# ScalarE makes part of GpSimd's tap products, the channel norm starts four panels sooner, and attention steps are cut in between key tiles

### What does this kernel compute?

```python
def trunk_layer(x, pos, attend, sc_hist, cf_hist, ffn_hist, p):
    xn = rmsnorm(x, p['norm1_g'])
    proj = xn @ p['w_in']
    q, k, v, sc_b, sc_c, sc_h, cf_a, cf_gate, gate_pre = jnp.split(proj, IN_SPLITS, axis=-1)
    ...
    y_attn, new_k, new_v = attend(q, k, v, p['attn_sinks'])
    y_attn = y_attn @ p['w_attn_out']
    ...
    y_sc = (sc_b * sc_conv) @ p['w_sc_out']
    glu = cf_a * jax.nn.sigmoid(cf_gate)
    cf_conv, new_cf = causal_dwconv(glu, cf_hist, p['cf_conv_w'])      # 31 taps for each channel
    y_cf = jax.nn.silu(layernorm(cf_conv, p['cf_ln_g'], p['cf_ln_b'])) @ p['w_cf_out']
    g_attn, g_sc, g_cf = jnp.split(jax.nn.sigmoid(gate_pre + p['b_gate']), 3, axis=-1)
    x = x + (g_attn * y_attn + g_sc * y_sc + g_cf * y_cf) @ p['w_o']
    ...
```

### Which lines change?

Four things change, the first two in layer 0 alone. GpSimd now has six tiles of tap sums instead of five and VectorE two instead of three; ScalarE makes 106 of GpSimd's tap products (three or four a panel in the head, two a panel in `ga`/`wa`) in rings of 6 and 4 buffers, and GpSimd only adds those. The sum of tile 7 is built up by VectorE in a PSUM bank and copied home by ScalarE. The norm begins at panel `ws` 0 instead of `ws` 2, in both layers. The attention steps are spread over the short convolution's panels by key tiles, so that a panel may be cut in two.

```diff
--- before.py
+++ after.py
@@ -73,7 +73,7 @@
 
 
 GROUPS, UNITS = zip(*(attention_units(l) for l in range(DEPTH)))
-LN_FIRST = 5
+LN_FIRST = 1
 TAPS_UNTIL = LN_FIRST
 LN_EVENTS = {}
 for _j, _events in enumerate(((("sum", 0),), (("sq", 0), ("sq", 1)), (("sq", 2), ("sq", 3), ("sqsum", 0), ("sqsum", 1)),
@@ -98,8 +98,12 @@
 GLU_ORDER = (4, 7, 5, 0, 6, 1, 3, 2)
 SHORT_FIRST = 2
 GATHER_TO, GATHER_AFTER = (2, 4, 6, KT), (1, 3, 5, KT - 1)
-DVE_GROUPS = (((7,), (0,), (1,)), ((7,), (0,), (1,), (2,)))
-POOL_GROUPS = (((4,), (5,), (6,), (3,), (2,)), ((4,), (5,), (6,), (3,)))
+POOL_TILES = ((4, 5, 0, 6, 3, 2), (4, 5, 6, 3))
+DVE_TAPS = ((((7,), {"cg": 2, "ca": 2, "v": 2}), ((1,), {"sc": 1, "sh": 1, "ga": 1, "wa": 1})),
+            (((7, 0, 1, 2), {"cg": 2, "ca": 2, "k": 2, "v": 2, "q": 3, "sc": 2, "sh": 2, "sb": 2, "ga": 2, "wa": 2, "gs": 2, "ws": 2}),))
+TAP_BANKS = ({7: 3}, {})
+MADE_HEAD, MADE_TAIL = {"cg": 3, "ca": 3, "k": 4, "v": 4, "q": 3}, {"ga": 2, "wa": 2}
+MADE_EARLY, MADE_LATE, OWN_EVERY = 6, 4, 7
 FIRST_N = GLU_N[0]
 REST_AFTER = 4
 KEEP_BUSY = {(0, 0): 12, (0, 1): 8, (0, 2): 24, (1, 1): 24}
@@ -148,14 +152,18 @@
             if l == 0 and REST_AFTER <= i <= REST_AFTER + KT:
                 steps.append(("rest", l, i - REST_AFTER, None))
         steps.append(("values", l, None, None))
-        units = len(UNITS[l])
-        left, total = list(short), len(short) - SHORT_FIRST
+        left = list(short)
         for _ in range(SHORT_FIRST):
             panel(l, *left.pop(0))
-        for n in range(units + LAG + 1):
+        units, tiles, begun = len(UNITS[l]) + LAG + 1, KT * len(left), 0
+        for n in range(units):
             steps.append(("unit", l, n, None))
-            while left and (total - len(left)) * (units + LAG + 1) < total * (n + 1):
+            upto_tile = tiles * (n + 1) // units
+            while upto_tile - begun >= KT:
                 panel(l, *left.pop(0))
+                begun += KT
+            if upto_tile > begun:
+                steps.append(("part", l, *left[0], count[0], upto_tile - begun))
         for kind, m in tail:
             ends = (l, 2) if kind == "wo" else (l + 1, 1) if kind == f"d{THIRDS[-1][0]}" else None
             if ends and m:
@@ -272,9 +280,11 @@
     P = sb("probs", [128, LAG + 1, 392])
     PT = sb("probs_turned", [128, 3, 512])
     spare_hi = over(nc.sbuf_base - 4 * ((LAG + 1) * 392 + 3 * 512), "spare_hi", [128, KT, MAIN[0]], F32R)
+    tap_early = over(nc.sbuf_base - 4 * ((LAG + 1) * 392 + 3 * 512), "tap_early", [128, MADE_EARLY, MAIN[0]], F32)
     tmp = sb("tmp", [128, 6, 260])
     sq = sb("squares", [128, 2, XW[0]])
     nt = sb("normed", [128, 3, XW[0]])
+    tap_behind = over(nc.sbuf_base - 4 * 3 * XW[0], "tap_behind", [128, MADE_LATE, MAIN[0]], F32)
     q1room = over(nc.sbuf_base - 4 * 5 * XW[0], "q_kv1", [128, KT * MAIN[0]], F32)
     sq_part = nt[:, :, :].rearrange("p a n -> p (a n)")[:, SPAN * (KT + 1) + GATHERED + SHIFT:][:, 0:MAIN[0]]
     tapped = sb("tap_products", [128, 2, MAIN[0]])
@@ -412,24 +422,49 @@
         a = SEG_A - CF_H
         return ((0, a, 0), (CF_OUT[1] - SEG_B, SEG_B, a))
 
-    def taps(groups):
-
-        return [(m, k) for tiles in groups for k in range(CF_K) for m in tiles]
+    def taps(tiles):
+
+        return [(m, k) for m in tiles for k in range(CF_K)]
+
+    def made_products(l):
+
+        if l:
+            return {}
+        def slots(kinds, first):
+            return [s[4] for s in STEPS if s[0] == "panel" and s[1] == l and s[2] in kinds and s[4] >= first for _ in range(kinds[s[2]])]
+
+        todo = taps(POOL_TILES[l])
+        early, late = slots(MADE_HEAD, 2), slots(MADE_TAIL, 0)
+        ahead = [i for i in range(len(todo)) if i % OWN_EVERY and todo[i][1]][0:len(early)]
+        behind = [i for i in range(len(todo) - 1, -1, -1) if i % OWN_EVERY and todo[i][1]][0:len(late)][::-1]
+        made = {}
+        for at_slot, chosen, ring in ((early, ahead, MADE_EARLY), (late, behind, MADE_LATE)):
+            for j, (p, i) in enumerate(zip(at_slot, chosen)):
+                made[todo[i]] = (p, ring, j, todo[chosen[j - ring]] if j >= ring else None)
+        return made
+
+    def made_room(ring, j):
+
+        return (tap_early if ring == MADE_EARLY else tap_behind)[:, j % ring, :]
 
     def tapped_by(l, m):
-        return "tap_late" if any(m in tiles for tiles in POOL_GROUPS[l]) else "tap"
+        return "tap_late" if m in POOL_TILES[l] else "tap_home" if m in TAP_BANKS[l] else "tap"
+
+    def tap_sum(l, m):
+
+        return PS[:, TAP_BANKS[l][m], 0:CF_OUT[l]] if m in TAP_BANKS[l] else acc(l)[:, m, :]
 
     def tap_share(l):
 
-        of = ({"cg": 2, "ca": 2, "k": 2, "v": 2, "q": 0, "sc": 1, "sh": 1, "sb": 1, "ga": 2, "wa": 2, "gs": 2, "ws": 2},
-              {"cg": 2, "ca": 2, "k": 2, "v": 2, "q": 3, "sc": 2, "sh": 2, "sb": 2, "ga": 2, "wa": 2, "gs": 2, "ws": 2})[l]
-        panels = [s[4] for s in STEPS if s[0] == "panel" and s[1] == l and s[2] in of
-                  and not (s[2] in ("gs", "ws") and 2 * s[3] + (s[2] == "ws") >= TAPS_UNTIL)
-                  and not (s[2] in ("cg", "ca") and s[3] in GLU_ORDER[0:2])
-                  for _ in range(of[s[2]])]
-        todo, share = taps(DVE_GROUPS[l]), {}
-        for i, p in enumerate(panels):
-            share.setdefault(p, []).extend(todo[i * len(todo) // len(panels):(i + 1) * len(todo) // len(panels)])
+        share = {}
+        for tiles, kinds in DVE_TAPS[l]:
+            panels = [s[4] for s in STEPS if s[0] == "panel" and s[1] == l and s[2] in kinds
+                      and not (s[2] in ("gs", "ws") and 2 * s[3] + (s[2] == "ws") >= TAPS_UNTIL)
+                      and not (s[2] in ("cg", "ca") and s[3] in GLU_ORDER[0:2])
+                      for _ in range(kinds[s[2]])]
+            todo = taps(tiles)
+            for i, p in enumerate(panels):
+                share.setdefault(p, []).extend(todo[i * len(todo) // len(panels):(i + 1) * len(todo) // len(panels)])
         return share
 
     def lowered(p):
@@ -586,7 +621,7 @@
                 pool.dma_start(VP[:, 5, :], vcache[l, :, :]).then_inc(*up("vc_in", l, 16))
             if step == "values":
 
-                n, todo = CF_OUT[l], taps(POOL_GROUPS[l])
+                n, todo, made = CF_OUT[l], taps(POOL_TILES[l]), made_products(l)
                 for i, (m, k) in enumerate(todo):
                     if k == 0:
                         pool.wait_ge(*upto("glu_given", (l, m)))
@@ -594,6 +629,12 @@
                     w = col(l, "cfw", m * CF_K + k)
                     if k == 0:
                         GP.tensor_scalar(dst, src, w, 1.0, ALU.mult, ALU.mult).then_inc(*up("tap_late", (l, m, k)))
+                        continue
+                    if (m, k) in made:
+                        _, ring, j, _ = made[m, k]
+                        pool.wait_ge(*upto("tap_late", (l, m, k - 1)))
+                        pool.wait_ge(*upto("tap_made", (l, m, k)))
+                        GP.tensor_tensor(dst, dst, made_room(ring, j), ALU.add).then_inc(*up("tap_late", (l, m, k)))
                         continue
                     part = tapped[:, i % 2, 0:n]
                     if i >= 2:
@@ -647,16 +688,18 @@
             for i in range(KEEP_BUSY.get((l, a), 0)):
                 T.matmul(PS[:, B_TURN[0], 0:STREAM], ones, ident, start=True, stop=True)
 
+        done = 0
         for step, l, a, b, *rest in STEPS:
-            if step == "panel":
+            if step in ("panel", "part"):
                 p = rest[0]
                 c0, n, nk, src = operand(l, a)
-                if l == 0:
-                    pe.wait_ge(*upto(*lowered(p)))
-                else:
-                    pe.wait_ge(*upto(f"w_in{slot_of(p)}", p))
-                if p >= BANKS:
-                    pe.wait_ge(*upto(*used(p - BANKS)))
+                if done == 0:
+                    if l == 0:
+                        pe.wait_ge(*upto(*lowered(p)))
+                    else:
+                        pe.wait_ge(*upto(f"w_in{slot_of(p)}", p))
+                    if p >= BANKS:
+                        pe.wait_ge(*upto(*used(p - BANKS)))
                 out = PS[:, p % BANKS, 0:max(n, STREAM)]
                 if p == PANELS:
                     pe.wait_ge(*upto("pads", 1))
@@ -664,7 +707,8 @@
                     pe.wait_ge(*upto("rest_lo", KT - 1))
                 if l and a == "k":
                     pe.wait_ge(*upto("operand_kv", KT - 1))
-                for k in range(nk):
+                until = nk if step == "panel" else rest[1]
+                for k in range(done, until):
                     ch = slice(128 * k, 128 * k + 128)
                     x = slice(c0, c0 + n)
                     last = k == nk - 1
@@ -682,8 +726,10 @@
                     T.matmul(out, wh[:, p % WS, ch], hi[:, x], start=k == 0, stop=False)
                     T.matmul(out, wh[:, p % WS, ch], lo[:, x], start=False, stop=False)
```

(32 more changed lines are left out.)

### Where does the old version spend its time?

The page is one execution under the profiler, slowest core; times in us unless marked ns, Lnnn a source line. Parts: engine busy times, 40 slices in busy tenths (PEclk is TensorE's granted clock), DMA queues, the critical chain, the costliest instruction groups (busy, mean ns, idle before and its releaser), DMA issues.

```text
span 999.3 us, 19622 instructions; the slowest of 8 cores (992.0 to 999.3 us)
## 1 busy us (share of the span) xinstructions
PE 935.7 (94%) x7348; PEld 891.6 (89%) x7348; DVE 650.9 (65%) x1467; ACT 417.9 (42%) x935; POOL 403.8 (40%) x647
## 2 busy tenths in 40 slices
PE   5998888998998989999999999899999999999994
PEld 4997877775998989989999999899879999899994
DVE  5899965665899666668878688957744421243341
ACT  5542355665443584556556465100441061221130
POOL 1799999999996200110000001288885000000002
PEclk8999988999999999999999999999999999999998
DMA  8745542332456756635666665798768998889970
GB/s 244 214 131 140 156 127 85 100 95 81 134 159 162 156 164 185 178 120 158 175 199 174 204 172 158 243 281 263 227 191 187 295 325 278 254 260 307 287 246 14
DMA packets 53423, 188.08 MB, mean 188 GB/s; under 512 B 6980, under 2 KB 7311, under 8 KB 53253
## 3 DMA queue, kind: packets, MB, share of 16 engines
q1 hardware_dynamic: 51408, 183.38, 61.7%
q0 software_dynamic: 1760, 2.75, 1.0%
q10 hardware_dynamic: 160, 0.69, 0.3%
HBM read 185.86 MB, written 1.06 MB: 187 GB/s over the span
## 4 chain that ended last, share of the span: by engine, by line
PE 66%; DVE 24%; ACT 5%; issue 4%; DMA 1%; POOL 1%; SPq 0%; DVEq 0%; ACTq 0%; POOLq 0%
PE ps L675 29%; PE ps L682 11%; PE ps L684 10%; PE ps L683 10%; DVE w_lo L1035 7%; DVE acc_short L1043 4%; PE ps L782 3%; DVE normed L1063 1%; ACT w_hi L793 1%; DMA w_slots<-in_weights 1%; PE ps L758 1%; PE ps L769 1%; DVE tmp L1198 1%; DVE normed L1299 1%; DVE xn_hi_lo L1308 1%
## 5 line engine op out<-in xcount | busy, mean ns | idle before, releaser
L682 PE MATMUL ps<-xn_hi_lo,w_hi 128*128 128x258 f32 (+3 forms) x944 | 279.5, 296 | 9.1 <-DVE xn_hi_lo L1308 3.2
L684 PE MATMUL ps<-xn_hi_lo,w_lo 128*128 128x258 f32 (+3 forms) x944 | 274.8, 291 | 0.0
L683 PE MATMUL ps<-xn_hi_lo,w_hi 128*128 128x258 f32 (+3 forms) x944 | 274.0, 290 | 0.0
L1035 DVE TENSOR_TENSOR w_lo<-w_slots,w_hi 128x1024 fp32r<-128x1024 f32 (+1 forms) x174 | 214.4, 1233 | 32.9 <-ACT w_hi L793 32.5
L793 ACT ACTIVATE w_hi<-w_slots 128x1024 fp32r<-128x1024 f32 (+1 forms) x174 | 182.0, 1047 | 126.8 <-PE ps L684 105.7
L675 PE MATMUL ps<-xn_whole,w_slots 128*128 128x128 f32 (+2 forms) x1888 | 224.7, 279 | 2.9 <-DVE xn_whole L1291 1.8
L675 PEld LDWEIGHTS ps<-xn_whole,w_slots 128*128 128x128 f32 x1888 | 219.8, 193 | 6.9 <-issue 5.2
L682 PEld LDWEIGHTS ps<-xn_hi_lo,w_hi 128*128 128x128 f32 x944 | 182.2, 193 | 17.3 <-issue 10.8
L604 POOL TENSOR_TENSOR acc_short<-acc_short,tap_products 128x258 f32<-128x258 f32 (+1 forms) x270 | 176.3, 653 | 40.4 <-POOL tap_products L601 0.8
L683 PEld LDWEIGHTS ps<-xn_hi_lo,w_hi 128*128 128x128 f32 x944 | 183.2, 194 | 0.3
L684 PEld LDWEIGHTS ps<-xn_hi_lo,w_lo 128*128 128x128 f32 x944 | 182.6, 193 | 0.3
(11 more groups left out here) (174 smaller groups left out, 1207.9 us busy)
## 6 DMA issues: line engine op xcount, KB each, us to landing
w_slots<-in_weights SPq DMA_DIRECT2D x316, 512.0 KB, 4.7
w_slots<-in_weights SPq DMA_DIRECT2D x32, 448.0 KB, 4.4
x_layer<-in_xt SPq DMA_DIRECT2D x4, 448.0 KB, 7.5
vec<-in_vecs SPq DMA_DIRECT2D x1, 800.0 KB, 14.0
q_kv<-in_types ACTq DMA_DIRECT2D x1, 516.0 KB, 5.2
cos_sin<-in_trig POOLq DMA_DIRECT2D x1, 448.0 KB, 5.2
cos_sin<-in_trig POOLq DMA_DIRECT2D x1, 392.0 KB, 8.4
out_y<-x_layer POOLq DMA_DIRECT2D x8, 39.0 KB, 1.9
```

The lines of the kernel that those rows point to most:

```text
L682: T.matmul(out, wh[:, p % WS, ch], hi[:, x], start=k == 0, stop=False)
L683: T.matmul(out, wh[:, p % WS, ch], lo[:, x], start=False, stop=False)
L684: end = T.matmul(out, wl[:, p % WS, ch], hi[:, x], start=False, stop=last)
L1035: V.tensor_tensor(wl[:, p % WS, 0:w], raw[:, p % RAWS, 0:w], f(wh[:, p % WS, 0:w]), ALU.subtract).then_inc(*up("w_lo", p))
```

### How fast was the old version?

| what | value |
|---|---|
| time, median of 3 runs | 1000.6 us (999.35 to 1004.52) |
| profiled execution: time, and span of its slowest core | 1001.06 us, 999.3 us |
| busy in the span: TensorE, VectorE, ScalarE, GpSimd | 935.7, 650.9, 417.9, 403.8 us |
| spans of the 8 cores | 992.0 to 999.3 us |
| mean granted TensorE clock of the 8 cores | 0.973 to 0.988 |
| layer 0's norm begins on TensorE (first sum of the tap sums) | 322.5 us |
| layer 1's norm: last of TensorE's sums starts | 799.9 us |
| GpSimd's last tap addition in layer 1 starts | 762.2 us |
| layer 0, `q` panels: from one `w_lo` to the next | 3.48 us (100.67, 104.15, 107.62 us) |

### What was expected?

The prediction took layer 0 to be bound by TensorE, by its idle time and clock. Its terms, 8 + 3 + 2.5 + 1.5 = 15 us less, gave 986 us, with a range of 974 to 1001.

### Did it help?

Run time went down by 0.8%.

The changed kernel takes 993.78 us (median of 5 runs, 992.8 to 995.43) beside 1001.8 us before (the middle of 999.35, 1000.6, 1002.97 and 1004.52 us): a ratio of 0.992 with a 95% interval of 0.9905 to 0.9935. That is 8.0 us less, about half of the 15 us that were forecast.

A forecast was written before the change was run, and what follows sets the result against it.

The forecast's parts named there:

- The step that failed: the head: Layer 0 weights: VectorE gives up 31 taps; of TensorE's 4.0 us of waits for `w_lo`, 1.5 us gained.
- the strongest way to the other side: GpSimd slower than ScalarE's products, ring waits delay weights, half the attention gain lost: about 1007 us; slower given 0.11.
- Attention: Layer 0 attention: most of TensorE's 11.0 us of waits for ScalarE's probabilities close, about 8 us gained.
- clock term: Layer 0 attention: with fewer gaps TensorE's clock recovers part of what 0.94 costs, some 3 us.
- The norm: Norm four panels sooner: the 2.8 us that the first `wc` panels wait for its result go, 2.5 us counted.
- What VectorE gives up: Layer 0: 31 taps of 0.73 us, 23 us, leave VectorE, but TensorE gains only 1.5 us in waits for `w_lo`.
- GpSimd early enough for the norm: Layer 0: a sixth tile but 106 products of 0.84 us less, so GpSimd's sums end in time; no gain counted.
- Layer 1: Second layer gains nothing: its taps end long before its norm, and TensorE hardly idles there.
- its smallest term: Layer 0: 1.5 us from TensorE's waits for `w_lo`, as VectorE gives up 31 taps.

### Why was the prediction wrong?

The main cause of the outcome: the cut panels, the moved taps and the earlier norm gained 19.9 us from the first scores on, and a new queue between ScalarE and GpSimd in the head took 12.8 us of it. Neither the cut nor the rest gains alone. Cutting the panels between attention steps brings TensorE to the norm sooner, and without the moved taps it then waits for the tap sums. All the rest without the cut gains 8.5 us from the first scores on, but its products cost 13.2 us in the head. Medians, in us:

| | attention | behind it, to layer 1 | head to first scores | whole |
|---|---|---|---|---|
| before | 123.5 | 392.6 | 104.8 | spans 995.0 us beside the cut alone |
| cut alone | 116.2 | 405.0 | 104.1 | spans 999.0 us |
| all but the cut | 122.8 | 384.8 | 118.0 | ratio 1.0035 (1.001 to 1.0061) |
| the change | 110.2 | 386.0 | 117.6 | ratio 0.992 (0.9905 to 0.9935) |

The first two columns add up to 516.1 us before, 521.2 with the cut alone, 507.6 without the cut, 496.2 with both: the cut is worth 11.4 us with the moved taps, and costs 5.1 us without them. With the total of each core taken first, and the median then, it is 11.9 and 3.6 us.

Step by step:

- **The step that failed: the head.** It was counted as 1.5 us of gain, because VectorE gives up 31 taps and TensorE had waited only 4.0 us for its weights. It lost 12.8 us. The 74 tap products that ScalarE makes in the head pass through six buffers that GpSimd empties at 1.3 us each. The prediction had seen this imbalance, and priced it at 11 us, but kept it as the strongest way to the other side instead of putting it into the sum. A ring takes up a difference in pace only until it is full; with a difference that stays, the producer then runs at the consumer's pace: ScalarE waited 20.2 us, in 24 waits, for buffers. The copies of the turned values stand behind the products in ScalarE's program, so they were late too, and TensorE waited 8.4 us for them. Ten buffers instead of six, with the same work, brought the head from 117.6 to 112.7 us; leaving out the 24 products of the `q` panels brought it to 108.9, with 104.8 us before. How much of what is left then is ScalarE's extra work was not tried by itself.
- **Attention: right in the waits, its clock term read from one core.** 8 us from closed waits and 3 us from the clock were expected. The stretch became 13.3 us shorter, of which 1.8 us are five key tiles that the cut moved behind it. TensorE's waits for ScalarE's probabilities, ahead of its transposes, fell from 11.0 to 4.2 us, and a wait of 1.6 us ahead of the last products with the values is gone: 8.4 us together. For the clock the prediction read the slowest core, at 0.94. Four of the eight cores had run attention at 0.99 or 1.00 already, in 121.1 to 122.7 us beside a median of 123.5; they too came down to about 110 us, by some 12 us in which the clock had next to no part. On the slowest core (129.1 us at 0.93) it gave some 6 us more, an estimate from the 122.7 us of two cores at 1.00. That the cut would give this by itself was not so: alone it gave 7.3 us, with the moved taps 12.6 (122.8 to 110.2), 1.8 us of key tiles in both. Which of the lighter VectorE and the lighter GpSimd makes the difference was not separated. The panels prepared during the 8.4 us wait give little of it: without the products of the `q` panels that wait is 1.2 us, and attention still takes 111.9 us.
- **The norm: right.** 2.5 us were expected. With the norm put back to its old place, and all else as changed, the part behind attention grew from 386.0 to 389.3 us, so its place is worth 3.3 us.
- **What VectorE gives up: right that it gains, in another place.** With the norm at its old place the part behind attention is still 3.3 us shorter than before, 5.1 us for the same work; there a wait of 2.8 us closed, for the low part of the short convolution's result (`short_lo`) from VectorE, which the prediction did not count.
- **GpSimd early enough for the norm: right, but with nothing to spare.** In the changed kernel TensorE still waits 0.7 us for the last tap. GpSimd had stood idle for 28.8 us until ScalarE's late products came, which are made with the panels of `ga` and `wa`; from 262 us on it worked to the end without such a wait. That the sums already stood close to the norm before was overlooked: they ended at 317.8 us, and TensorE's first sum for the norm came at 318.9 us. With the cut alone it came at 312.5 us, and waited 6.6 us for GpSimd.
- **Layer 1: right.** 340.6 us before and after.

So the forecast of 15 us missed by its smallest term: the gains came to 19.9 us instead of 13.5, and the head to -12.8 instead of +1.5.

### What carries over to other kernels?

When work is handed from one engine to another through a ring, compare the two paces first, by the durations of the rows with their gaps; if the consumer is slower, its deficit over the whole stretch belongs in the sum, and whatever stands behind the producer in its own order waits as well. Before a stage is shortened, look at when the side work that must join after it is done: shortening attention alone was worth less than nothing here, since the tap sums set the norm. Two changes of which each loses alone can gain together, so a term should be priced with the other in place. And a clock read on the slowest core is not the clock of the other seven: look at all of them before it is given a term.

### What did the runs show of the hardware?

A GpSimd tap product of 128x258 took 0.48 to 0.49 us while VectorE was idle, and 1.45 to 1.71 us while VectorE's subtraction of the weights ran beside it; two such products ended 0.27 and 0.34 us after that subtraction did (315.01 after 314.74, 317.47 after 317.13). The subtraction itself took 1.21 us in one case and 1.67 us in the other, where a GpSimd addition was running as it began. The Trainium skill, on the page "SBUF — State Buffer", section "SBUF: two separate sides", says that VectorE with two SBUF inputs and a GpSimd instruction that reads SBUF exclude each other for a whole instruction; these rows agree. The first product's row begins 0.23 us before the subtraction's, but a tap of VectorE with two SBUF inputs was still running then.

A tap that VectorE adds up in a PSUM bank took 489 ns where a tap of the same size in SBUF had taken 731 ns (40 to 97 us in the changed kernel and in the one before):

```profile
L1103 DVE TENSOR_TENSOR w_lo<-w_slots,w_hi 128x1024 fp32r<-128x1024 f32 x14 | 20.7, 1476 | 0.7 <-ACT w_hi L841 0.7
L1111 DVE SCALAR_TENSOR_TENSOR ps<-glu,vec,ps 128x258 f32<-128x258 f32 x28 | 13.7, 489 | 0.8
```

In the same stretch the subtraction of the weights went up from 1298 to 1476 ns, so 28 taps saved 6.8 us (28 x 0.242), and 14 subtractions cost 2.5 us (14 x 0.178) more. What of the latter is due to GpSimd's additions with two SBUF inputs was not tried by itself. The tap in PSUM is not faster as such: once GpSimd had stopped, at 317.14 us in the kernel before, two taps in SBUF took 1.00 us together (from 318.77 us, and again from 320.82). So the 242 ns are time lost beside GpSimd.
